# Six places for value pages, earlier logarithms, a factor by transposes, and column strips for the query norms

### Which function is being tuned?

```python
q = l2norm(q) * (DK_A ** -0.5)          # x * rsqrt(sum(x*x) + EPS)
k = l2norm(k)
lmat = a_mat + jnp.eye(c)               # a_mat strictly lower, per head and chunk
sol = triangular_solve(lmat, rhs, lower=True, unit_diagonal=True)
...
# sampled tokens, attention over pages
a = sb_weights(z, valid)                # z = q . cache_k[page] * scale + bias
o = einsum('bhqk,bkhd->bqhd', a, cache_v[page_table])
```

### Which lines change?

Six edits. (1) Quad 1's loads stand directly behind the weight load of their tile on SP, ahead of the key pages. (2) Row b = 1 has six page places, four in `kring` and two in columns of `cT` that values fill later; SP loads page by page, each as soon as its own place is free. (3) ACT does logarithms and roots of key heads 4 and 5 ahead of the weight split of u = 11, and a `load_logs` at u = 10 loads one table for exponentials and logarithms. (4) cumulate(3) and chain_arg(3) go one place later. (5) Query norms: four matmuls of 132 columns per head, on four column strips of one bank; ACT copies four pieces. (6) Factor by transposes: QL x T and the subtraction from T are replaced by a transpose of the updated U (`tt`, a new step in the bank order) and a DVE copy into T; POOL's clearing of QL goes, one key page moves from the end of chunk 0 to the start of chunk 1, and bank waits are set anew.

```diff
+CHUNK_PAGES["R", 1] = CHUNK_PAGES.pop(("o", 0)) + CHUNK_PAGES["R", 1]
-CHUNK_ORDER = ["ks", ("q1", 32), "ot", "vn", ("up", 32), "qs", "kv", ("q1", 64), "o2", ("up", 64), "tk", "kq", "tv"]
+CHUNK_ORDER = ["ks", ("q1", 32), "ot", "vn", ("up", 32), "qs", "kv", ("tt", 32), ("q1", 64), "o2", ("up", 64), "tk", "kq", "tv"]
...
-SUMS_AT = {(0, 7): 0, (1, 5): 1, (2, 1): 2, (4, 0): 3, (4, 7): 4, (6, 0): 5, (6, 4): 6, (7, 2): 7}
+SUMS_AT = {(0, 7): 0, (1, 5): 1, (2, 1): 2, (4, 1): 3, (4, 7): 4, (6, 0): 5, (6, 4): 6, (7, 2): 7}
-ARG_AT = {(1, 0): 0, (1, 3): 1, (4, 0): 3}
+ARG_AT = {(1, 0): 0, (1, 3): 1}
...
+CONV_ROOM = [(0, 1, 2, 3), (4, 5, 0, 1), (2, 3, 5, 0), (1, 2, 3, 5)]
+CONV_FREE = {(5, 2): 5, (5, 3): 5, (6, 0): 5, (6, 1): 5, (6, 2): 6, (6, 3): 6, (7, 0): 6, (7, 1): 7, (7, 2): 7, (7, 3): 7}
+CONV_LOADS = {15: [(4, 0), (4, 1), (4, 2), (4, 3)], 16: [(5, 0), (5, 1)], 18: [(5, 2), (5, 3), (6, 0), (6, 1)],
+              19: [(6, 2), (6, 3), (7, 0)], 20: [(7, 1), (7, 2), (7, 3)]}
...
-        conv_rings = [at(2 * A8, 4, D), kring]
+        conv_ring = at(2 * A8, 4, D)
+        late_rows = [at(2 * A8 + 4 * TOKENS, D), at(2 * A8 + H * TOKENS - D, D)]
...
+            def conv_loads(u):
+                for n, i in CONV_LOADS.get(u, ()):
+                    b, g = quad_of(n)
+                    if (n, i) == (QUADS, 0):
+                        sp.wait_ge(k_used, K_CHUNKS)
+                        sp.wait_ge(v_used, QUADS)
+                    if (n, i) in CONV_FREE:
+                        sp.wait_ge(v_used, CONV_FREE[n, i])
+                    row = page_row(b, 4 * g + i)
+                    sp.dma_start(conv_pages[n][i].unsqueeze(1), io["cache_v"][bass.ds(row, 1), :, :].rearrange("a p n -> p a n"))\
+                      .then_inc(v_in[quad_ring(n)][i], 16)
...
                         w_load(sp, T_SEG + t + 3)
+                    if CONV_QUADS.get(t - 2 * KT - 1) == 0:
+                        v_quad(1)
                     if 2 <= s < 5:
                         for b, p in K_ISSUE.get((s, j), []):
                             k_page(b, p)
...
-                for i in range(2):
-                    m = mm(ps[0:H, 6 + i, 0:LP // 2], pick[:, H - 1 - h:2 * H - 1 - h],
-                           qsq[h % 3][:, i * (LP // 2):i * (LP // 2) + LP // 2], start=(h == 0), stop=(h == H - 1))
+                w = LP // 4
+                for i in range(4):
+                    m = mm(ps[32 * i:32 * i + H, 6, 0:w], pick[:, H - 1 - h:2 * H - 1 - h],
+                           qsq[h % 3][:, i * w:i * w + w], start=(h == 0), stop=(h == H - 1))
...
                         if s == 64:
-                            after("dve", c, ("T", 32), g)
+                            after("dve", c, ("U", 32), g)
+                            if c == 1:
+                                after("dve", 0, "qk", g)
+                            elif c:
+                                after("act", c - 1, "qs", g)
...
-                        if s == 32:
-                            for h in heads(g):
-                                m = mm(place(c, ("up", s), h, w, 256), QL[:, h, :], even(T[:, h:h + 1, :], s)[:, 0],
-                                       start=True, stop=True)
                         m.then_inc(g_pe, 1)
+                def level_turned(c):
+                    for g in G2:
+                        after("dve", c, ("U", 32), g)
+                        for h in heads(g):
+                            m = tr(place(c, ("tt", 32), h, P), U[:, h, :], ident[:, :])
+                        m.then_inc(g_pe, 1)
...
+                    if n == 11:
+                        for h in (4, 5):
+                            k_log(h)
+                        for h in (4, 5):
+                            k_root(h)
                     if s < 5:
                         splits(t)
...
-                        if n in (8, 12):
+                        if n in (8, 10, 12):
                             load_logs()
...
+                        if n == 20:
+                            act.wait_ge(v_used, 6)
...
+                def turned_32(c):
+                    for g in G2:
+                        after("pe", c, ("tt", 32), g)
+                        v.tensor_copy(even(Tm[c % 2][:, hs(g), :], 32), even(wide(c, ("tt", 32), g, P), 32))\
+                            .then_inc(g_dve, 1)
...
                         conv_rows(2, 4)
                         split_lo(dve, T_Z)
+                    turned_32(d)
                     pages("S", c)
...
+                    if (s, q) == (4, 1):
+                        chain_arg(3)
```

More of the change, by code:

```diff
@@ L469, in build @@
                        for b in (obT, xn)], [vring, kring]]
-        conv_rings = [at(2 * A8, 4, D), kring]
+        conv_ring = at(2 * A8, 4, D)
+        late_rows = [at(2 * A8 + 4 * TOKENS, D), at(2 * A8 + H * TOKENS - D, D)]
+        conv_pages = [[conv_ring[:, i, :] for i in range(4)] for _ in range(QUADS)]
+        conv_pages += [[(late_rows[m - RING] if m >= RING else kring[:, m, :]) for m in ms] for ms in CONV_ROOM]
         vsum_conv = [at(2 * A8, D), kring[:, 0, :]]
@@ L728, in build @@
             pe_keys += both(c, "vn") + level(d, "up", 32) + both(c, "qs" if c else "kq") + both(c, "kv")
[L729 removed]
+            pe_keys += level(d, "tt", 32) + level(d, "q1", 64) + both(c, "o2") + level(d, "up", 64)
             pe_keys += both(d, "tk", "kq", "tv") if more else both(c, "ot")
@@ L1003, in _ @@
                         v_quad(0)
-                    if t - 2 * KT - 1 in CONV_QUADS:
-                        if CONV_QUADS[t - 2 * KT - 1] not in (QUADS - 1, 2 * QUADS - 1):
-                            v_quad(CONV_QUADS[t - 2 * KT - 1] + 1)
+                    if CONV_QUADS.get(t - 2 * KT - 1) in (1, 2):
+                        v_quad(CONV_QUADS[t - 2 * KT - 1] + 1)
+                    if t - 2 * KT - 1 >= 2 * KT:
+                        conv_loads(t - 2 * KT - 1)
                     if (s, j) == (2, 3):
@@ L1217, in v_quad @@
                     pe.wait_ge(v_in[r][i], 16 * quad_use(n))
-                ring = conv_rings[b] if b < 2 else quad_rings[n >= N_EARLY][r]
+                pages = conv_pages[n] if b < 2 else [quad_rings[n >= N_EARLY][r][:, i, :] for i in range(4)]
                 late = n >= N_EARLY
@@ L1223, in v_quad @@
                         m = mm(ps[32 * i:32 * i + 32, (6 if b >= 2 else 4) + half, :], w,
-                               ring[:, i, 512 * half:512 * half + 512],
+                               pages[i][:, 512 * half:512 * half + 512],
                                start=(n == N_EARLY if late else g == 0), stop=(n == N_QUAD - 1 if late else g == QUADS - 1))
@@ L1499, in level_second @@
                         wait_read(pe, T_Z - 2)
-                        after("pool", 0, "zq")
                     for g in G2:
                         after("act", c, ("q1", s), g)
-                        if s == 64 and c:
-                            after("dve", c - 1, "S", g)
+                        if s == 64:
+                            after("dve", c, ("T", 32), g)
                         for h in heads(g):
@@ L1556, in own_products @@
                         after("dve", c, "qk", g)
+                        after("dve", c, "S", g)
                         if c:
@@ L2037, in q_rows @@
                 act.wait_ge(n_ss, H)
-                nc.scalar.copy(halves(nrow), ps[0:H, 6:8, 0:LP // 2]).then_inc(n_act, 1)
+                w = LP // 4
+                for i in range(4):
+                    m = nc.scalar.copy(nrow[:, i * w:i * w + w], ps[32 * i:32 * i + H, 6, 0:w])
+                m.then_inc(n_act, 1)
             def sampled_norm():
@@ L2284, in _ @@
                             k_log(2 * n - 13)
-                        if n in (11, 12):
-                            k_log(2 * n - 18)
-                            k_log(2 * n - 17)
                         if n == 12:
-                            k_log(H)
+                            for h in (6, 7, H):
+                                k_log(h)
                         if n == 8:
@@ L2292, in _ @@
                                 k_root(h)
-                        if n in (11, 12):
-                            k_root(2 * n - 18)
-                            k_root(2 * n - 17)
                         if n == 12:
-                            k_root(H)
+                            for h in (6, 7, H):
+                                k_root(h)
                         if n >= 3:
```

39 lines of the change are left out of this document (20 added, 19 removed).

### Where does the old version spend its time?

The page is one execution under the profiler, slowest core; times in us unless marked ns, Lnnn a source line. Parts: engine busy times, 40 slices in busy tenths (PEclk is TensorE's granted clock), DMA queues, the critical chain, the costliest instruction groups (busy, mean ns, idle before and its releaser), DMA issues.

```text
span 1364.5 us, 27710 instructions
## 1 busy us (share of the span) xinstructions
PE 1307.3 (96%) x10479; PEld 1204.3 (88%) x10479; DVE 801.0 (59%) x2973; ACT 520.0 (38%) x788; POOL 184.6 (14%) x261
## 2 busy tenths in 40 slices
PE   6999999999999899999999999999999999999998
PEld 5999977787798688878988788999999999999998
DVE  5688759967989678887564323355544444432222
ACT  4333367635864432334334332234422222222222
POOL 2000001100720064400310000001111111110000
PEclk9999999999989999999899999999999999999999
DMA  8659968759635565989779985423333333332332
GB/s 300 184 170 326 316 221 307 260 187 346 228 101 170 188 232 194 369 301 325 220 240 346 374 282 194 141 84 87 93 93 93 94 93 93 93 90 86 89 97 75
DMA packets 256859, 265.56 MB, mean 195 GB/s; under 512 B 22987, under 2 KB 215677, under 8 KB 255927
## 3 DMA queue, kind: packets, MB, share of 16 engines
q1 hardware_dynamic: 256295, 262.75, 59.4%
q10 hardware_dynamic: 432, 1.06, 0.2%
HBM read 244.26 MB, written 19.70 MB: 193 GB/s over the span
## 4 chain that ended last, share of the span: by engine, by line
PE 69%; DVE 9%; SPq 8%; DMA 6%; issue 3%; ACT 3%; POOL 1%; POOLq 0%; ACTq 0%; DVEq 0%
PE ps L1178 53%; PE ps L1304 3%; PE ps L1223 3%; SPq L783 2%; DMA wring<-in_w_in 2%; DMA kring<-in_cache_v 2%; DVE kring L2439 2%; SPq L851 1%; PE ps L1315 1%; PE ps L1289 1%; SPq L634 1%; SPq L786 1%; DVE wring_split L648 1%; PE ps L1539 1%; DVE wring L2439 1%
## 5 line engine op out<-in xcount | busy, mean ns | idle before, releaser
L1178 PE MATMUL ps<-obT_split,wring_split 128*128 128x268 f32 (+2 forms) x1296 | 264.8, 286 | 0.0
L1178 PE MATMUL ps<-obT_split,qv_split 128*128 128x260 f32 (+2 forms) x1024 | 214.7, 291 | 2.6 <-issue 1.0
L648 DVE TENSOR_TENSOR wring_split<-wring,vring_split 128x1024 fp32r<-128x1024 f32 (+1 forms) x92 | 118.6, 1290 | 149.7 <-ACT vring_split L642 149.7
L1178 PEld LDWEIGHTS ps<-obT_split,wring_split 128*128 128x128 f32 (+1 forms) x1296 | 202.1, 189 | 0.5
L1178 PE MATMUL ps<-obT_split,vring_split 128*128 128x260 f32 (+1 forms) x960 | 197.4, 287 | 0.7 <-issue 0.7
L1178 PE MATMUL ps<-xn_split,vring_split 128*128 128x260 f32 (+1 forms) x960 | 194.6, 284 | 0.0
L1178 PE MATMUL ps<-xn_split,qv_split 128*128 128x260 f32 (+2 forms) x896 | 182.7, 285 | 0.0
L1178 PEld LDWEIGHTS ps<-obT_split,qv_split 128*128 128x128 f32 (+1 forms) x1024 | 158.4, 189 | 21.5 <-issue 17.0
L1178 PEld LDWEIGHTS ps<-obT_split,vring_split 128*128 128x128 f32 x960 | 149.3, 190 | 3.2 <-issue 2.9
L1178 PEld LDWEIGHTS ps<-xn_split,vring_split 128*128 128x128 f32 x960 | 149.4, 190 | 0.1
L642 ACT ACTIVATE vring_split<-wring 128x1024 fp32r<-128x1024 f32 (+1 forms) x92 | 95.0, 1034 | 129.8 <-DMA wring<-in_w_ffn_out 84.5
(11 more groups left out here) (433 smaller groups left out, 2079.3 us busy)
## 6 DMA issues: line engine op xcount, KB each, us to landing
wring<-in_w_in SPq DMA_DIRECT2D x72, 512.0 KB, 6.7
kring<-in_cache_k SPq DMA_DIRECT2D x64, 512.0 KB, 5.5
kring<-in_cache_v SPq DMA_DIRECT2D x48, 512.0 KB, 5.5
wring<-in_w_ffn_in SPq DMA_DIRECT2D x44, 512.0 KB, 3.8
vring<-in_cache_v SPq DMA_DIRECT2D x32, 512.0 KB, 5.7
vring<-in_cache_k SPq DMA_DIRECT2D x24, 512.0 KB, 5.7
R<-in_cache_k SPq DMA_DIRECT2D x24, 512.0 KB, 6.9
R<-in_cache_v SPq DMA_DIRECT2D x16, 512.0 KB, 6.9
```

The source lines that it names most:

```text
L648: nc.vector.tensor_tensor(fr(w_part(wlo[:, p % RING, :], p)), w_part(wring[:, p % RING, :], p), w_part(w_high(p), p), ALU.subtract).then_i ...
L1178: last = mm(ps[0:m, tile_bank(t) + i, 0:n], fr(w), fr(x[k][:, a + i * n:a + i * n + n]), start=(k == 0 and w is w_h and x is hi), stop=(k ...
```

### How long did it take before?

| | us |
|---|---|
| median of 3 runs | 1365.74 (1363.12 to 1373.39) |
| profiled execution, device time | 1366.6 |
| its span | 1364.5 |
| TensorE busy | 1307.3 (96%) |
| mean granted TensorE clock | 0.987 |

### Faster or slower?

The edit saved 0.86% of the run time.

The median of seven runs of the changed kernel is 1354.93 us (1350.90 to 1356.87), of the kernel before 1365.74 (1363.12 to 1373.39): ratio 0.9914, 95% interval 0.9895 to 0.9934. That is 10.8 us less. The time lies in the forecast's range (1335 to 1355) by 0.1 us, and three of the seven runs lie above it; the forecast itself, 1342.6, promised 23 us. The 1% line (1352.1) was not reached: what the prediction had called "same", at a chance of 0.16, is what came. The profiled execution took 1350.9 us with a span of 1348.9; against the profiled execution before (1366.6) that is 15.7 us.

A forecast was written before the change was run, and what follows sets the result against it. TensorE, busy for 96% of the span, was taken as the bound, so only its waits, low clock or removable work counted, with DVE next. Terms -3.0 - 5.9 - 9.9 - 5.2 = -24.0 from 1366.6 gave 1342.6 us; range 1335 to 1355.

The forecast's parts named there:

- same: Whole kernel: the time stays within about 1% of the kernel before, not below 1352.1 us; chance 0.16.
- Quad 1's loads: Row 1's first quad: pages land 1.3 us earlier, wait falls from 3.04 to 1.7 us, clock loss goes; -3.0 us.
- rival C: Chunk stage and quad 1: DMA takes the gain of both, giving 1350 us; chance 0.11.
- Logarithms: At u = 11: the 2.76 us wait and clock losses go, a new 1.4 us wait comes at sum_v(0); -5.9 us.
- Tile 14 to chunk 0: Conv tile 14 to first chunk: DVE's idle time vanishes, chunk 0 starts 11.6 us earlier, 1.7 clock cost; -9.9 us.
- signs of being wrong: DVE idle before a split between u = 19 and 22; long low clock behind short waits; over 5 us more value-page waits.
- common cap: Tile 14 to chunk 0: DVE's path lets chunk 0 start 11.6 us earlier, not sooner whatever TensorE saves.
- Chunk stage: Chunk 0 saves 0.9 us, chunk 0 to 1 saves 4.3 by a shorter "on" wait, chunks 1 to 3 nothing; -5.2 us.
- Rival A: TensorE's clock: the waits that stay lower it as the long ones did, giving 1349 us; chance 0.15.
- Rival D: Chunk stage: slower through a low clock on small matmuls; 1383 us with 80 us of such work; chance 0.03.
- Rival E: Query norms and quad 1: strips do not overlap and quad 1's pages land as late as now; 1346 us; chance 0.09.

The follow-up runs named there:

- no_quad1_order: Changed kernel with edit 1 undone, quad 1's loads behind the key pages again: 1352.38 us, ratio 0.9932 to the kernel before.
- no_logs: Changed kernel with edit 3 undone, logarithms and roots of heads 4 and 5 behind the u = 11 split again: 1351.28 us, ratio 0.9927.
- quad11_first: Changed kernel with quad 11's loads issued directly behind quad 10's, ahead of key pages 6 and 7 and inverse 3: 1345.33 us, ratio 0.9855.
- quad11_and_arg: quad11_again with chain_arg(3) one place earlier on VectorE, ahead of the nine inversion steps: 1343.75 us, ratio 0.9859 to the kernel before.
- no_strips: Changed kernel with edit 5 undone, two matmuls of 264 columns a head and one ACT copy: 1357.02 us, ratio 0.9931 to the kernel before.
- no_six: Changed kernel with edit 2 undone, quads 5 to 7 loaded whole into kring's four places: 1361.66 us, ratio 0.9992 to the kernel before.
- no_factor: Changed kernel with all parts of edit 6 undone: 1355.08 us, ratio 0.9932 to the kernel before.
- after_again: The changed kernel run once more, nothing altered: 1350.44 us, ratio 0.9891 to the kernel before.
- quad11_no_factor: Changed kernel with quad 11's loads moved ahead and edit 6 undone: 1352.76 us, ratio 0.9913 to the kernel before.
- quad11_again: The kernel of quad11_first run once more, nothing altered: 1347.49 us, ratio 0.9872 to the kernel before.
- before_six_only: The kernel before with edit 2 alone, six page places: 1362.14 us, ratio 0.9974 to the kernel before.
- q11_and_page15: Changed kernel with quad 11's loads ahead and key page 15 moved from the end of chunk 3 to chunk 4: 1350.77 us, ratio 0.9911.

### Why was the prediction right or wrong?

The direction was right, and most of the waits aimed at fell as worked out. The sum was 10 us too large by the profiles, 12 by the medians. That the range was still met, by 0.1 us, is luck. No single term was off by that much; each was worked out as if what stands behind it would pass the gain on. Up to chunk 0 the forecast promised 18.8 us and 15.1 came; behind it 5.2 more were promised and 1.2 were lost. Against the profiled execution, less 1.7 us by which it had started earlier before any changed part, 13.9 us came of the 24.0 forecast.

**Quad 1's loads (-3.0)** failed. The wait itself fell as worked out (1.49; forecast 1.7) and the quad took 1.92 us. But the term stopped at quad 1: at a DMA share of 1.03 the pages of quad 2 moved back, and quad 3 stood 0.7 us earlier than before. `no_quad1_order` puts the step's net effect at 0, within what one profile can show. That was rival C's part on quad 1, which I priced at 2.5 and gave, with the chunk stage, a chance of 0.11.

**Logarithms (-5.9)**: at tile 14 the two steps together brought 6.4 us (forecast 8.9). The new wait at sum_v(0) was 0.26, not 1.4. What failed is that the term was added to the next one in full. It also was not this edit's own: `no_logs` is at the same place at tile 14, where the wait that is left, 1.51 us, did not come with a low clock.

**Tile 14 to chunk 0 (-9.9)**: measured -8.7 (95.4 us before, 86.7 after). The mechanism is shown: in the nine profiles with six places on the changed kernel, edit 1, 3, 5 or 6 undone or not (without `quad11_first`, late by 3 us already at tile 14), chunk 0 starts at 180.1 to 181.9, though tile 14 varies from 92.2 to 95.4; only moving chain_arg(3) brought it to 177.7. VectorE sets it, as moving a step of VectorE alone shows. Two heads of q_norm took 0.64 us, 0.48 from start to next start in `quad11_and_arg` (423.43 to 423.91), as forecast (0.45), and the profile of no_strips shows nothing bought by it up to chunk 0. Two things were mis-sized. VectorE's path was taken as 78.4 us from ACT's split of tile 14, with that split following TensorE. But VectorE hardly waits for this split any more (0.79 us at 390.34 after, where it was 3.80 at 398.42), so of TensorE's gain ahead of tile 14 about the last 3 us did not pass through: while tile 14 varies from 95.4 down to 92.2 chunk 0 keeps its place. And VectorE's idle time did not all vanish: 2.17 us stayed in front of the last split, one of the signs of being wrong that the prediction had named. The cause is `chain_arg(3)`: the forecast moved it without a price, it stands behind nine inversion steps on VectorE, and quad 4 waits for it (1.36 us). With it moved ahead VectorE's gap was gone and chunk 0 started 2.7 us earlier (`quad11_and_arg`).

VectorE's split of tile 14, before and after:

```profile
398.42 1.23 DVE L648 TENSOR_TENSOR wring_split<-wring,vring_split 128x1024 fp32r<-128x1024 f32 x1 [3.80 <-ACT vring_split L642]
```

```profile
390.34 1.23 DVE L656 TENSOR_TENSOR wring_split<-wring,vring_split 128x1024 fp32r<-128x1024 f32 x1 [0.79 <-ACT vring_split L650]
```

Which edit earned it was wrong too. I gave 5.3 to the query norms and 3.0 to the six places, behind a common cap. `no_six` and `no_strips` say 7.0 and 0 up to chunk 0 (9 to 10 and 6.2 by the medians, the second with no place found for it): with four places the pages set the pace and shorter norms only lengthen the wait for them.

**Chunk stage (-5.2)**: the term was right up to outputs(0), where `no_factor` gives 4.3, and the wait for "on" went from 2.81 to 1.59. The step that failed is "its start moves with chunk 1's vn, its length does not". The loads of quad 11 do not move with chunk 1: on SP they stand behind key pages 6 and 7, and went out only 2.2 us earlier than without the edit. I read "96% busy from 544.7 to 660" and took a full DMA for the only thing that could be late, and did not read the queue's order ahead of 544.7, where DMA's share was 0.63 after the change. The price of rival C (1350) came near the time, but in the chunk stage by this other way: with the order changed and the same bytes the gain was there.

**The clock.** Rival A held in part. Waits of 1.36 to 1.75 us in front of a quad cost nothing (1.92 us each), one of 1.89 did in `after_again` and 5.27 did after (3.64), while 2.14 had not the earlier trace rows:

```profile
426.43 3.21 PE L1243 MATMUL ps<-kring,dw 128*32 128x512 f32 x16 [1.89 <-DVE dz L2519]
```

The length of a wait does not decide it: behind the same 1.90 us quad 4 took 1.93 in `no_six` and 1.92 in `quad11_no_factor`, but 2.97 in `quad11_again`, and quad 5 of `no_six` took 1.92 behind 3.24. Behind the 2.23 us in front of outputs(3) the last chunk took 1.6 us more than before, and 4.7 more in `quad11_again`. Before, the wait there was 0.67, because TensorE was later: chunk 3 took 18.8 us in both, but its clock was 0.91 before and 1.00 after.

```profile
609.92 1.09 PE L1571 MATMUL ps<-ident,qv 128*128 128x128 f32 x8 [0.67 <-DVE qv L2755]
```

The forecast counted no loss in the last chunk. The Trainium skill (TensorE: Matmul & The Clock Gate, Part 1) says that the place of a clock change varies from run to run; the traces agree: the same kernel has 0.89 and 1.00 from 370 to 385 in its two profiles.

**Rival D** did not come: 0.92 to 1.00 through the chunk stage up to outputs(3). **Rival E**'s first half is refuted: sixteen records of 132 columns in 0.64 us, so the strips overlap, and at the 0.055 us per 128 columns of the earlier trace rows the eight matmuls need 0.45 of the 0.48 us from start to next start. The Trainium skill (TensorEngine Tiling (Array Packing), Key Properties) says that a change of tiling mode drains TensorE; these rows leave no time in which a drain could be seen. The rival's second half, quad 1's pages landing as late as now, did not come: the wait of quad 1 fell from 3.04 to 1.49 us. What it left out are the quads behind.

Two slips of the working changed nothing: all bounds together give 1333.6, not 1330, and of the 6.6 us of `kring` waits only 5.1 belong to row 1, as the sum itself has it.

What stays open: the move of cumulate(3) was not undone by itself, and no kernel had edits 1 and 3 undone together. The medians of `no_strips` and `no_factor` are 6.2 and 4.6 us above `after_again`, while their profiles end within 1 us of it. The choice of the profiled runs makes part of this, and the mean clock does not explain the rest; where those us lie is not shown.

### What carries over to other kernels?

Where two engines race, terms that lie ahead of the slower one don't add up: give each the time at which the slower engine would get there by itself, and count the sum once. When a stage is shortened, go through the DMA queue entry by entry and ask of each load whether what it stands behind moves along; here four loads that stood behind two waiting ones cost some 5 us while DMA's share was 0.63. And undo each edit by itself at the end, with a profile and with enough runs: here one of six carried most of the gain, one gave 5 us once its neighbour in the queue was moved, and three (1, 3 and 5) showed nothing in the profiles when they were undone one at a time, though for one of them (the strips) the medians disagree.

### What was not expected of the hardware?

The same wait of 2.23 us in front of outputs(3) was followed by very different clocks over the next six us: 0.76 in `no_factor`, 0.59 to 0.60 in the two profiles of the changed kernel, 0.51 in `before_six_only`. And 0.74 and 0.77 stood behind waits of 0.67 and 0.30 (`before`, `q11_and_page15`), so the clock is low there without a long wait too. The last chunk, small matmuls of 16 partitions, took 19.1 to 25.3 us with it. The runs of one kernel differ by up to 12.6 us (`no_quad1_order`, 1349.57 at 0.991 and 1362.20 at 0.980), more than the whole change brought.
